# Output projection of the merge as seven block products

### What does this kernel compute?

```python
h = RMSNorm_pre(x)
[q_r, k_r, v_r, g_r, q_s, k_s, v_s, gate_r, gate_s] = h @ W_in
y_r = (swish(g_r) * GroupNorm(Retention_chunkwise(q_r, k_r, v_r))) @ W_ret_out
y_s = SWA_GQA_sinks_ALiBi(q_s, k_s, v_s) @ W_swa_out
x  += RMSNorm_post((sigmoid(gate_r) * y_r + sigmoid(gate_s) * y_s) @ W_out)   # W_out 1024 x 1024
x  += RMSNorm_post(relu(RMSNorm_pre(x) @ W_up)^2 @ W_down)                    # 1024 x 4096, 4096 x 1024
```

### What was edited?

A group's `mT` is taken as 2 x 2 blocks (token half by feature half), `w_out` as 2 x 2 blocks as well, and the product is formed as seven products of four matmuls of 512 columns. VectorE makes five sums of `mT` blocks (`ms`) and combines the products, ScalarE copies one out of PSUM, GpSimd multiplies two of the four results by the gain. The `w_out` block sums (`wz`) are four more weight parts made by GpSimd in the first stage ahead of the up parts (36 parts in all, 13 in the first stage, 12 instead of 9 in the merge, 11 in up), stored to HBM and loaded at the start of the merge in place of `wo`. `wz` lies where the first two up-weight tiles were loaded during the merge, so up quads start with weights 7 and 3, weight 7 is loaded in two pieces at the end of the merge, and weights 0 and 1 once the last group's seven products are done; those products are placed inside up quads 0 and 1. The 16 gate-weight loads, before one in each of chunks 0 to 15, are issued in chunks 1, 3, ... 25 and 27, 28, 29.

```diff
 NG = NT // 2
 QR, KR, VR, GR, QS, KS, VS = 0, 512, 1024, 2048, 3072, 3584, 3712
-NSF, NSM = 13, 9
+NSF, NSM, NSW, NS = 13, 12, 4, 36
 NU = 52
 
 
...
     NQ = 64
-    quads = [(0, 0), (0, 1), (1, 0), (1, 1)] + [(g, q) for g in (0, 1) for q in range(2, 8)]
+    quads = [(0, 7), (1, 7), (0, 3), (1, 3)] + [(g, q) for g in (0, 1) for q in (4, 2, 0, 1, 5, 6)]
     quads += [(g, q) for g in range(2, 6) for q in range(8)]
     quads += [(g, q) for g in (6, 7) for q in range(5)] + [(g, q) for q in range(5, 8) for g in (6, 7)]
...
@@ -375,6 +381,19 @@
         for p in (4, 5, 1, 2, 3, 7, 6):
             pe_at[n, p] = len(pe_at) + 1
     c_at = {5: 1, 1: 2, 2: 3, 7: 4, 6: 5}
+    z_order = (4, 5, 1, 2, 3, 7, 6)
+    ms_order = (5, 1, 2, 7, 6)
+    z_steps = tuple("s%d" % p for p in ms_order) + ("51", "1", "12", "o12", "o21", "o11", "o22")
+
...
-            for p, a in UP_COPIES:
+            for p, a in part_copies(s):
                 pool.tensor_copy(out=wout[:, p - 1, :], in_=t[:, a, :]).then_inc(po_wp, 1)
+
+        gate_loads = list(range(1, 27, 2)) + [27, 28, 29]
 
         pool_root(pool, 1)
 
@@ -1066,12 +1096,12 @@
             sink_shift(c)
             if s < NSF:
                 sums(s, 0, 2) if c % 2 == 0 else sums(s, 4, 5)
-            if c < 16:
-                k, hf = divmod(c, 2)
+            group_root(c)
+            if c in gate_loads:
+                k, hf = divmod(gate_loads.index(c), 2)
                 pool.dma_start(out=wg[:, k, hf * 1024:(hf + 1) * 1024],
                                in_=w_in_d[k * 128:(k + 1) * 128, 3840 + hf * 1024:3840 + (hf + 1) * 1024]
                                ).then_inc(ld_wg, 16)
-            group_root(c)
             if s < NSF:
                 sums(s, 2, 4) if c % 2 == 0 else copies(s)
...
+    def pe_z_product(pe, g, p, b, first, lhs):
+        for k in range(4):
+            ins = pe.matmul(bank[b][:], lhsT=lhs(k), rhs=wz[:, p - 1, k, :], start=(first and k == 0), stop=(k == 3),
+                            skip_group_check=not first)
+        ins.then_inc(pe_z, 1)
+
+    def pe_z_sums(pe, g, p, b, first):
+        i = ms_order.index(p)
+        pe.wait_ge(ve_z, zv_at(g, "s%d" % p))
+        pe_z_product(pe, g, p, b, first, lambda k: ms[:, i, k, :])
+
+    def pe_z_451(pe, g):
+        m = mT[g % 2]
+        if g == 0:
+            pe.wait_ge(ld_wz, 16)
+            pe.wait_ge(ve_sw, 2 * NT)
+            pe.wait_ge(ve_ret, 4 * NT)
+        else:
+            pe.wait_ge(ve_z, zv_at(g - 1, "o21"))
+            pe.wait_ge(ac_bs, zb_at(g - 1, 2))
+        pe.wait_ge(po_m, 4 * g + 4)
+        pe_z_product(pe, g, 4, 5, True, lambda k: m[:, 4 + k, 128:256])
+        if g >= 1:
+            pe.wait_ge(ve_z, zv_at(g - 1, "o22"))
+        pe_z_sums(pe, g, 5, 7, True)
+        if g >= 1:
+            pe.wait_ge(ve_z, zv_at(g - 1, "o11"))
+        pe_z_sums(pe, g, 1, 6, True)
+
+    def pe_z_237(pe, g):
+        m = mT[g % 2]
+        pe.wait_ge(ac_bs, zb_at(g, 0))
+        pe_z_sums(pe, g, 2, 5, False)
+        pe.wait_ge(ve_z, zv_at(g, "51"))
+        pe_z_product(pe, g, 3, 7, False, lambda k: m[:, k, 0:128])
+        pe.wait_ge(ve_z, zv_at(g, "1"))
+        pe_z_sums(pe, g, 7, 6, False)
+
+    def pe_z_6(pe, g):
+        pe.wait_ge(ve_z, zv_at(g, "o12"))
+        pe.wait_ge(ac_bs, zb_at(g, 1))
+        pe_z_sums(pe, g, 6, 7, False)
+
     def pe_second(pe):
-
-        def out(g):
-            if g == 0:
-                pe.wait_ge(ld_wo, 16 * 8)
-                pe.wait_ge(ve_sw, 2 * NT)
-                pe.wait_ge(ve_ret, 4 * NT)
-            for cc in range(2):
-                if g >= 1:
-                    pe.wait_ge(ve_btmp, 2 * (2 * (g - 1) + cc) + 2)
-                for ct in range(2):
-                    for j in range(4):
-                        pe.wait_ge(po_m, 4 * g + j + 1)
-                        for dt in range(2 * j, 2 * j + 2):
-                            ins = pe.matmul(bank[4 + 2 * cc + ct][:], lhsT=mT[g % 2][:, dt, cc * 128:(cc + 1) * 128],
-                                            rhs=wo[:, dt, ct * 512:(ct + 1) * 512], start=(dt == 0), stop=(dt == 7))
-                    ins.then_inc(pe_z, 1)
-
         for g in range(NG):
             if g >= 1:
                 pe_merge(pe, g, 0)
-                out(g - 1)
-            for j in range(1, 4):
-                pe_merge(pe, g, j)
-        out(NG - 1)
+                pe_z_451(pe, g - 1)
+            pe_gate_r(pe, g, 1)
+            pe_gate_s(pe, g, 1)
+            if g >= 1:
+                pe_z_237(pe, g - 1)
+            pe_mix(pe, g, 1)
+            if g >= 1:
+                pe_z_6(pe, g - 1)
+            pe_merge(pe, g, 2)
+            pe_merge(pe, g, 3)
...
         load_wu(act, 4)
-        out(NG - 1)
-        load_wu(act, 5)
+
+    def act_z_copy(act, g):
+        act.wait_ge(pe_z, z_at(g, 4))
+        if g >= 1:
+            act.wait_ge(ve_z, zv_at(g - 1, "o11"))
+        else:
+            act.wait_ge(pe_g, 2 * NT)
+            for i in range(3):
+                act.wait_ge(st_xT[i], 16 * len(range(i, NT, 3)))
+        act.copy(out=zd[:], in_=bank[5][:]).then_inc(ac_bs, 1)
+
+    def act_z_square(act, g, i, src):
+        c = 2 * g + i % 2
+        hf = (1, 0, 0, 1)[i]
+        if i >= 2:
+            act.wait_ge(ac_bs, zb_at(g, i - 1))
+        elif g >= 1:
+            act.wait_ge(ac_bs, zb_at(g - 1, i + 3))
+        if g >= 1:
+            act.wait_ge(ac_css, 2 * g)
+        if c >= 4:
+            act.wait_ge(po_bms, 2 * (c - 4) + 1)
+        act.activation(out=junk[:, i % 2 * 512:(i % 2 + 1) * 512], in_=src, func=AF.Square,
+                       accum_out=bss[c % 4][:, hf:hf + 1]).then_inc(ac_bs, 1)
+
+    def act_z_squares(act, g):
+        act.wait_ge(ve_z, zv_at(g, "o12"))
+        act_z_square(act, g, 0, bank[7][:])
+        act.wait_ge(ve_z, zv_at(g, "o21"))
+        act_z_square(act, g, 1, bank[5][:])
+        act.wait_ge(ve_z, zv_at(g, "o11"))
+        act_z_square(act, g, 2, z11[:])
+
+    def act_z_square22(act, g):
+        act.wait_ge(ve_z, zv_at(g, "o22"))
+        act_z_square(act, g, 3, zf[:])
...
+            return mT[g % 2][:, 4 * f:4 * f + 4, tok * 128:(tok + 1) * 128]
+
+        dve.wait_ge(po_m, 4 * g + 4)
+        if g >= 1:
+            dve.wait_ge(pe_z, 7 * g)
+        else:
+            dve.wait_ge(pe_ms, 2 * NT)
+            dve.wait_ge(pe_pv, 2 * NT)
+            dve.wait_ge(ld_PT[0], 16 * NT)
+        for i, (a, b, op) in enumerate((
+                (blk(0, 0), blk(0, 1), ALU.add), (blk(0, 0), blk(1, 1), ALU.add), (blk(1, 0), blk(1, 1), ALU.add),
+                (blk(0, 1), blk(1, 1), ALU.subtract), (blk(1, 0), blk(0, 0), ALU.subtract))):
+            dve.tensor_tensor(out=ms[:, i], in0=a, in1=b, op=op).then_inc(ve_z, 1)
+
+    def dve_z_51(dve, g):
+        dve.wait_ge(ac_bs, zb_at(g, 0))
+        dve.wait_ge(pe_z, z_at(g, 5))
+        dve.tensor_tensor(out=zd[:], in0=zd[:], in1=bank[7][:], op=ALU.subtract).then_inc(ve_z, 1)
+        dve.wait_ge(pe_z, z_at(g, 1))
+        dve.wait_ge(ve_z, zv_at(g, "51"))
+        if g >= 1:
+            dve.wait_ge(ve_x1, 4 * g)
+        dve.tensor_tensor(out=zf[:], in0=bank[6][:], in1=zd[:], op=ALU.add).then_inc(ve_z, 1)
+
+    def dve_z_237(dve, g):
+        dve.wait_ge(pe_z, z_at(g, 2))
+        dve.wait_ge(ve_z, zv_at(g, "1"))
+        dve.tensor_tensor(out=zf[:], in0=zf[:], in1=bank[5][:], op=ALU.subtract).then_inc(ve_z, 1)
+        dve.wait_ge(pe_z, z_at(g, 3))
+        dve.tensor_tensor(out=z12[:], in0=bank[7][:], in1=gpm[:, 512:1024], op=ALU.mult).then_inc(ve_z, 1)
+        dve.tensor_tensor(out=z21[:], in0=bank[5][:], in1=gpm[:, 0:512], op=ALU.mult).then_inc(ve_z, 1)
+        dve.wait_ge(pe_z, z_at(g, 7))
+        dve.tensor_tensor(out=z11[:], in0=bank[6][:], in1=zd[:], op=ALU.add).then_inc(ve_z, 1)
+
+    def dve_z_6(dve, g):
+        dve.wait_ge(pe_z, z_at(g, 6))
+        dve.wait_ge(ve_z, zv_at(g, "12"))
+        dve.tensor_tensor(out=zf[:], in0=zf[:], in1=bank[7][:], op=ALU.add).then_inc(ve_z, 1)
+
     def dve_post(dve, c):
-        b = 4 + 2 * (c % 2)
-        dve.wait_ge(po_brs, c + 1)
+
+        g, tok = divmod(c, 2)
+        lo, hi = ((z11, z12), (z21, zf))[tok]
+        dve.wait_ge(po_brs, 2 * c + 2)
+        dve.wait_ge(ve_z, zv_at(g, ("o12", "o21")[tok]))
         dve.wait_ge(ld_xres[c % 4], 16 * (c // 4 + 1))
-        if c >= 1:
-            dve.wait_ge(ve_x1, 2 * c)
-        for hf in range(2):
-            dve.scalar_tensor_tensor(out=btmp[:, hf, :], in0=bank[b + hf][:], scalar=bss[c % 4][:, 3:4],
-                                     in1=gpm[:, hf * 512:(hf + 1) * 512], op0=ALU.mult, op1=ALU.mult
-                                     ).then_inc(ve_btmp, 1)
-        for hf in range(2):
-            sl = slice(hf * 512, (hf + 1) * 512)
-            dve.wait_ge(ve_btmp, 2 * c + hf + 1)
-            dve.tensor_tensor(out=xres[c % 4][:, sl], in0=xres[c % 4][:, sl], in1=btmp[:, hf, :],
-                              op=ALU.add).then_inc(ve_x1, 1)
+        for hf, src in ((0, lo), (1, hi)):
```

(213 more changed lines are left out.)

57 lines of the change are left out of this document (23 added, 34 removed).

### Where does the old version spend its time?

How to read it: one execution, slowest core, us unless ns; L and a number is a source line. 1 busy time by engine, 2 the same in 40 slices (tenths; PEclk the granted TensorE clock), 3 DMA queues, 4 the chain that set the end, 5 groups by cost and what they waited for, 6 DMA issues and landing times.

```text
span 1995.7 us, 49751 instructions; the slowest of 8 cores (1990.1 to 1995.7 us)
## 1 busy us (share of the span) xinstructions
PE 1940.6 (97%) x16428; PEld 1366.5 (68%) x16428; DVE 1182.8 (59%) x2283; ACT 837.9 (42%) x1820; POOL 788.2 (39%) x1008
## 2 busy tenths in 40 slices
PE   6999999999999999999999999999999999999997
PEld 3556666777776787887878778888888744444443
DVE  4875777777776634444444456666665555555553
ACT  5544555555555523232332326666666611111111
POOL 4303544444442245564622233666663222222222
PEclk9999999999999999999999999999999999999999
DMA  9957998988878896887446437566666874544451
GB/s 176 201 102 172 196 198 197 207 203 197 192 187 161 161 244 176 241 211 206 154 133 158 134 133 258 173 186 189 189 190 200 287 266 169 176 173 169 169 179 64
DMA packets 343578, 368.00 MB, mean 184 GB/s; under 512 B 214816, under 2 KB 269216, under 8 KB 338464
## 3 DMA queue, kind: packets, MB, share of 16 engines
q1 hardware_dynamic: 323712, 324.96, 58.1%
q0 software_dynamic: 15296, 22.55, 8.0%
q10 hardware_dynamic: 4320, 17.30, 2.6%
HBM read 210.87 MB, written 125.83 MB: 169 GB/s over the span
## 4 chain that ended last, share of the span: by engine, by line
PE 87%; DMA 5%; DVE 2%; issue 2%; ACT 2%; SPq 1%; POOL 1%; ACTq 0%; DVEq 0%; POOLq 0%
PE bank L1923 18%; PE bank L1566 18%; PE bank L1227 11%; PE bank L611 10%; PE bank L1220 8%; PE bank L605 8%; PE bank L1282 5%; DMA PTs<-P 3%; PE bank L413 2%; PE bank L423 2%; DMA xb<-xprev 1%; ACT P L834 1%; PE bank L730 1%; PE bank L701 1%; PE bank L740 1%
## 5 line engine op out<-in xcount | busy, mean ns | idle before, releaser
L1566 PE MATMUL bank<-hb,wu 128*128 128x256 bf16 x2560 | 302.6, 272 | 4.5 <-ACT u L1668 2.1
L1923 PE MATMUL bank<-wv,uc 128*128 128x512 bf16 x1280 | 281.5, 379 | 0.5 <-DVE f L2034 0.5
L1566 PEld LDWEIGHTS bank<-hb,wu 128*128 128x128 bf16 x2560 | 246.1, 98 | 42.7 <-issue 11.7
L611 PE MATMUL bank<-winA,xT 128*128 128x512 bf16 (+1 forms) x1288 | 249.4, 349 | 0.0
L1227 PE MATMUL bank<-xTg,wg 128*128 128x256 bf16 x2048 | 235.2, 273 | 0.0
L1923 PEld LDWEIGHTS bank<-wv,uc 128*128 128x128 bf16 x1280 | 125.2, 98 | 151.7 <-issue 1.0
L1227 PEld LDWEIGHTS bank<-xTg,wg 128*128 128x128 bf16 x2048 | 200.8, 98 | 26.9
L605 PE MATMUL bank<-xT,winA 128*128 128x128 bf16 x3336 | 202.4, 219 | 0.1
L605 PEld LDWEIGHTS bank<-xT,winA 128*128 128x128 bf16 x3336 | 189.2, 98 | 7.5 <-issue 0.2
L611 PEld LDWEIGHTS bank<-winA,xT 128*128 128x128 bf16 x1288 | 114.5, 98 | 109.2 <-issue 4.2
L1429 POOL TENSOR_TENSOR mT<-t,t 128x512 bf16<-128x512 f32 x64 | 81.1, 1268 | 193.9 <-DVE t L1388 193.9
(11 more groups left out here) (139 smaller groups left out, 3364.3 us busy)
## 6 DMA issues: line engine op xcount, KB each, us to landing
uT<-u_s SPq DMA_DIRECT2D x16, 2048.0 KB, 9.7
u_s<-uo SPq DMA_DIRECT2D x104, 256.0 KB, 2.9
xin<-x SPq DMA_DIRECT2D x32, 512.0 KB, 5.7
xres<-x SPq DMA_DIRECT2D x32, 512.0 KB, 4.9
out<-xres SPq DMA_DIRECT2D x32, 512.0 KB, 3.7
cx<-out SPq DMA_DIRECT2D x16, 1024.0 KB, 6.0
out<-cx SPq DMA_DIRECT2D x32, 512.0 KB, 2.6
wv<-wv_s SPq DMA_DIRECT2D x14, 1024.0 KB, 9.9
```

Source lines behind the costliest of these rows:

```text
L611: ins = pe.matmul(bank[b][:, off:off + n], lhsT=xT[c % 3][:, k, :], rhs=winA[:, k, c0:c0 + n], start=(k == 0), stop=(k == 7))
L1566: ins = pe.matmul(bank[b][:, t * 256:(t + 1) * 256], lhsT=wu[q][:, p - 1, k, t * 128:(t + 1) * 128], rhs=rhs(k), start=(first and t == 0 a ...
L1923: ins = pe.matmul(bank[b][:], lhsT=lhs(k // 2, k % 2), rhs=wv[p][k // 8][:, k % 8, :], start=(first and k == 0), stop=(k == 15), skip_grou ...
```

### How long did it take before?

| | |
|---|---|
| time, median of 3 runs | 1999.87 us (1994.56 to 2000.1) |
| profiled execution | 1997.45 us, its span 1995.7 us (slowest core) |
| PE busy | 1940.6 us (97%) |
| DVE, ACT, POOL busy | 1182.8, 837.9, 788.2 us |
| merge, start of group's output projection to the next | 31.36 us, of which DVE 13.9, ACT 9.7, POOL 17.1 busy |
| granted TensorE clock, mean of the slowest core | 0.995 |
| HBM traffic | 169 GB/s over the span |

### Faster or slower?

Slower: a run takes 2.7% more time than it did.

The changed kernel takes 2055.15 us (median of 4 executions: 2049.64, 2052.86, 2057.45 and 2228.77) against 1998.22 us for the kernel before on the same chip: ratio 1.0274, 95% interval [1.0252, 1.0297], slower. In some executions of several kernels here, as in the one of 2228.77 us, the cores of one die ran longer at a lower granted clock (0.863 to 0.873 beside 0.986), and ratios, intervals and comparisons leave such executions out. The profiled execution has a span of 2048.1 us on its slowest core.

What follows compares the result with a forecast made beforehand. TensorE was taken to bound the merge, busy all 31.36 us of a group. Terms: -13.8 (products) + 2 (up start) - 3 + 2 (gate loads), about -13 us, so 1987 us, range 1980 to 1996.

Steps and rivals of the forecast that it cites:

- I expect no steady wait: In the merge, each of the seven products waits only for work that had a gate or mix block of TensorE's time.
- fill groups in which GpSimd has room: In the merge, three extra weight-sum parts go into groups where GpSimd has room; it had 17.05 us of work in 31.36.
- The gain of the products: Output projection in the merge: 28 matmuls instead of 32, 0.86 us less a group, 13.8 us over 16 groups.
- The room of the products' steps: In the merge, work the products wait for had a gate block (some 7 us) or mix block (some 5 us) to finish.
- VectorE's added work: In each merge group, five block sums and the combinations were put at 2 to 4 us of VectorE.
- The rival named: Seven products make TensorE wait 1.5 us a group, 24 in all, time about 2010 us; slower by over 0.3% given 0.06.
- The borders: Merge start about even with `wz` for `wo`; up start charged 2 us; gate loads credited 3 us and charged 2.
- the spread gate loads: First stage: 3 us credited for relieving the first chunks, 2 charged for three loads beside the stage's last weight loads.
- The weight burst at the start of up: Weights 0 and 1 join it: 3.7 MB, some 10 us, mostly hidden by the reordered quads; charged 2 us.

### Why was the prediction wrong?

It forecast 1987 us, 1980 to 1996; the kernel takes 2055.15 us beside 1998.22.

**The main cause.** The `w_up` and `w_down` weights are turned into weight parts by GpSimd, one part in each group of the merge, in a single sums tile `vout` that SyncE's queue stores to HBM. The change lets GpSimd make each part one group earlier, while its store still stands in SyncE's turn of the following group, behind the `h` stores of the group in which the part was made and the next transposes. The next part waits for that store (76.1 us in 11 waits, none before), and what GpSimd does afterwards comes late, above all the gain on which x1, `h` and so the `h` stores hang. That closes a loop of 36 us, against 30.5 us of TensorE's own work a group. With only the store moved up, ahead of those `h` stores, the waits for it shrank to one of 4.2 us, the merge took 497.0 us instead of 554.5, and the kernel 1990.48 to 2001.28 us. With the order put back, the sums a group later again as well and all else of the change kept, the merge took 484.9 us and the kernel 1984.6 us, 0.8% less than the kernel before. The same order of sums and stores put into the kernel before, with its eight products, made that take 2104.34 us.

**The step that failed** is "I expect no steady wait", and with it that the added parts "fill groups in which GpSimd has room". Room was judged by busy time, 17.05 of 31.36 us, and it was there: 20.43 of 36.33 us after. What the sum left out is that a part needs not only 7.3 us of GpSimd but its tile back, and when that comes is set by a transfer's place in another engine's queue. The term for it stood at nothing; it measured 70 us of merge (554.5 against 484.9). The diff showed both moved lines, the sums from part g-1 to part g and the store to ahead of the x1 stores; the prediction looked at the seven products alone and never asked in which group each part's store is issued.

**The gain of the products** was sized rightly: 32 matmuls of 0.216 us became 28, 0.86 us a group. The three groups behind the last weight part start 30.50 us apart, and without the loop the merge fell from 499.0 to 484.9 us, 14.1 us, where the 15 groups whose products lie in that stretch give 13.0 at 0.86 us. So 1984.6 us lies near the forecast 1987, but that is the time of another order of sums and stores than the one that was changed to.

**The room of the products' steps** was sized wrongly. The prediction gave them "a gate block (some 7 us) or a mix block (some 5 us)" of TensorE's time. In the trace of the kernel before, the starts of a gate block and of the mix behind it lie 3.5 us apart, and the mix takes 2.6 us:

```profile
819.90 3.66 PE L1227 MATMUL bank<-xTg,wg 128*128 128x256 bf16 x32
823.39 1.91 PE L1220 MATMUL bank<-retTg,wro 128*128 128x256 bf16 x16
825.14 1.04 PE L1220 MATMUL bank<-swaTg,wso 128*128 128x256 bf16 x8
```

VectorE's added work was also more than the 2 to 4 us that were put for it: 18.9 us in a group against 13.9 before. That half the room and more work still made no wait, once the order was put back, was luck.

**The rival named**, that the products' steps on VectorE and ScalarE make TensorE wait 1.5 us a group, had the right sign and not the cause: with the order put back these steps are unchanged, and in the merge TensorE waits only once, 3.1 us for the last chunk of the first stage, as it did before the change (2.5 us).

**The clock** was in no term. The waits themselves sum to 47.5 us on the slowest core; from the 485 us that the merge needs to 554.5 it is some 70. The rest is largely speed: in the 3.3 us right behind the wait of 9.52 us the granted clock is 0.51, the lower level of 1.2 GHz, and 16 matmuls of the mix took 3.49 us instead of 1.91; the gate products took 17.1 us more in all than before. The Trainium skill, "TensorE: Matmul & The Clock Gate", Part 1, says that the default state is throttled and activity releases the throttle; the trace agrees, with 0.51 behind that wait and 1.00 in a group that has none.

**The borders.** The first stage was put at a net gain of 1 us (3 credited for the spread gate loads, 2 charged), and the merge began 7.5 us earlier, 5.9 with the order put back. The gate loads alone moved its begin by 3 us, within the spread of the cores, and the kernel's time not measurably (ratio 0.9988 [0.9974, 1.0003]); what gave the rest stays open. The weight burst at the start of up was charged 2 us. From the last gate product to the first down product it took 416.7 us with the order put back, 415.5 before, where 0.86 us less of products was due: about 2 us, as charged, but not for the reason given. The largest new wait there, 2.4 us, is for VectorE's block sums `hb`, not for weights; no wait for the late weights shows, in a stretch at 342 GB/s.

### What carries over to other kernels?

A helper engine with idle time can still hold up the kernel, as GpSimd did here while busy for 20.43 of 36.33 us: for each buffer that it refills, find the transfer that empties it, what stands ahead of that transfer in its queue, and whether any of that waits for the helper's own later work. If so there is a loop, and its length (36 us here) counts against the period of the busiest engine (30.5 us), as its busy time does. When a diff moves a producer and its store relative to each other, write down for one group the order of both queues before looking at the arithmetic saved.

### What did the runs show of the hardware?

A short idle time can cost TensorE more than itself, and not each time alike. Behind 2.58 us of waiting 32 gate matmuls took 5.32 us, behind 3.05 us in the next group 3.65 us, which is their usual time. The Trainium skill, "Trainium Kernel Development and Optimization", Key Constraints, says that transfers issued from the SP, ACT and POOL queues run on the same 16 DMA engines, so that issuing from several only saves issue time. No run here moved the store to another queue, but in this loop it was the place in one queue that cost: a part was ready at 882.7 us and its store was issued at 905.94, while the stores themselves landed in 5.2 to 6.9 us.
